# A two-layer model on eight cores: early expert loads, placement of empty visits, attention masks as minima, and a split of the weight casts

### What does this kernel compute?

```python
def window_gqa(h, hc, w_qkv, sink, w_o, need_ctx):
    q, k, v = qkv_split(h @ w_qkv)          # 16 query heads, 4 key heads of 64
    qc, kc, vc = qkv_split(hc @ w_qkv)      # 256 context keys
    q = apply_rope(q, ang); k = apply_rope(k, ang)
    ...
    # one block of 128 queries: sink, 256 context keys, 3 blocks of 128 keys
    valid = ((abs(kpos[None, :] - qpos[:, None]) <= 128) & (kpos >= 0)[None, :] & (kpos < n)[None, :])
    s_win = where(valid, qi @ kw, -inf)
    p = softmax(concatenate([s_sink, s_ctx, s_win]))
    return p[ctx] @ vc + p[win] @ vw

def moe(h, w_router, b_router, w_gate, w_up, w_down):
    s = sigmoid(h @ w_router)
    # the best of 4 groups of experts by its two largest s + b, then the two largest in it
    ...
    for e in range(16):                     # gates are zero but for the two
        out += gates[..., e:e + 1] * ((silu(h @ w_gate[e]) * (h @ w_up[e])) @ w_down[e])

def reference(...):
    # layer 0: x += g1 * chunk_gmlp(h); x, ctx += g2 * moe(h2)   (18 tiles of 128 tokens)
    # layer 1: x += g1 * window_gqa(h, hc); x += g2 * moe(h2)    (16 tiles)
    return rmsnorm(x, final_g)
```

### What was edited?

`route` hands out spare visits in two passes in place of one: first one more to each expert, from the second on, that has at most two, in order, while visits are left, then one more to each that has at most three. In `stage_moe` the weight loads of the first five visits are issued as soon as their indices are there, ahead of the tables for the row gathers; so that slot 4 is free for it, the tables' operands move to another region. In attention the mask matmuls are gone: VectorE takes the minimum of the exponentials and a table of 3e38 and 0 after ScalarE, and the products with masked blocks come last in each sum. Of the nine experts' casts in `stage_attend`, three move to `stage_qkv`, a piece of 24 rows of each table in each of the first 16 of its 18 tiles, issued behind the gathers of the tile four ahead.

```diff
@@ -782,9 +782,12 @@
 RING = 6
 YB = 3
 LEAD = RING - 4
+AT_ONCE = 5
 EW = 12288
 GU = 8192
 EARLY_CAST = 7
+MID_CAST = 3
+LATE_CAST = NE - EARLY_CAST - MID_CAST
 CAST_ROWS = EARLY_CAST * 128 // 16
 NO_ROW = 4096
 WALL_OFF = BASE
@@ -884,13 +887,14 @@
     step(e.tensor_tensor(out=Q.cnt[:], in0=tot.unsqueeze(2).to_broadcast([128, NE, 18]),
                          in1=thr.unsqueeze(1).to_broadcast([128, NE, 18]), op=ALU.is_gt), "cnt")
     step(e.tensor_reduce(out=Q.vis[:], in_=Q.cnt[:], axis=AX.X, op=ALU.add), "vis")
-    step(e.tensor_reduce(out=Q.total[:], in_=Q.vis[:], axis=AX.X, op=ALU.add), "total")
-    step(e.scalar_tensor_tensor(out=Q.roomy[:], in0=Q.vis[:], scalar=RUN - 0.5, in1=later, op0=ALU.is_lt, op1=ALU.mult), "roomy")
-    step(e.tensor_tensor(out=Q.cnt[:, :, 0:16], in0=tri, in1=Q.roomy[:].unsqueeze(1).to_broadcast([128, NE, NE]), op=ALU.mult), "roomy_tri")
-    step(e.tensor_reduce(out=Q.base[:], in_=Q.cnt[:, :, 0:16], axis=AX.X, op=ALU.add), "roomy_before")
-    step(e.tensor_scalar(out=Q.base[:], in0=Q.base[:], scalar1=Q.total[:, 0:1], scalar2=nv - 0.5, op0=ALU.add, op1=ALU.is_lt), "spare")
-    step(e.tensor_tensor(out=Q.roomy[:], in0=Q.roomy[:], in1=Q.base[:], op=ALU.mult), "more")
-    step(e.tensor_tensor(out=Q.vis[:], in0=Q.vis[:], in1=Q.roomy[:], op=ALU.add), "filled")
+    for most in (RUN - 2, RUN - 1):
+        step(e.tensor_reduce(out=Q.total[:], in_=Q.vis[:], axis=AX.X, op=ALU.add), ("total", most))
+        step(e.scalar_tensor_tensor(out=Q.roomy[:], in0=Q.vis[:], scalar=most + 0.5, in1=later, op0=ALU.is_lt, op1=ALU.mult), ("roomy", most))
+        step(e.tensor_tensor(out=Q.cnt[:, :, 0:16], in0=tri, in1=Q.roomy[:].unsqueeze(1).to_broadcast([128, NE, NE]), op=ALU.mult), ("roomy_tri", most))
+        step(e.tensor_reduce(out=Q.base[:], in_=Q.cnt[:, :, 0:16], axis=AX.X, op=ALU.add), ("roomy_before", most))
+        step(e.tensor_scalar(out=Q.base[:], in0=Q.base[:], scalar1=Q.total[:, 0:1], scalar2=nv - 0.5, op0=ALU.add, op1=ALU.is_lt), ("spare", most))
+        step(e.tensor_tensor(out=Q.roomy[:], in0=Q.roomy[:], in1=Q.base[:], op=ALU.mult), ("more", most))
+        step(e.tensor_tensor(out=Q.vis[:], in0=Q.vis[:], in1=Q.roomy[:], op=ALU.add), ("filled", most))
     step(e.tensor_tensor(out=Q.cnt[:, :, 0:16], in0=tri, in1=Q.vis[:].unsqueeze(1).to_broadcast([128, NE, NE]), op=ALU.mult), "tri")
     step(e.tensor_reduce(out=Q.base[:], in_=Q.cnt[:, :, 0:16], axis=AX.X, op=ALU.add), "base")
     e.tensor_tensor(out=Q.vis[:], in0=Q.vis[:], in1=Q.base[:], op=ALU.add)
@@ -1033,7 +1037,7 @@
     Q.vm = W.t("vm", [128, NT0, 51], BF16)
     Q.ve = W.t("ve", [128, 51, NE], F32)
     Q.ev, Q.bst, Q.qv, Q.run, Q.slot, Q.tk = (W.t(name, [128, 51], F32) for name in ("ev", "bst", "qv", "run", "slot", "tk"))
-    P = slot_region(4, "pcm")
+    P = Region(nc, R.cur, SM_OFF, "pcm%d" % layer)
     Q.rr = [P.t("rr%d" % i, [128, NT0, 128], BF16) for i in range(2)]
     Q.vv = [P.t("vv%d" % i, [128, T, 2, nv], BF16) for i in range(2)]
     wgu, wdn = (C.wgu, C.wdn) if layer == 1 else (I.wgu[0], I.wdn[0])
@@ -1079,6 +1083,9 @@
             if layer == 1:
                 e.wait_ge(E.w_cast.sem, E.w_cast.at(NE * 128))
             e.wait_ge(E.routed.sem, E.routed.at((layer, "loads")))
+            for v in range(AT_ONCE):
+                load(v, E.w_gu, wgu, 0, GU)
+                down_weights(v)
             e.wait_ge(E.routed.sem, E.routed.at((layer, "tables")))
             for v in range(LEAD):
                 row_load(v)
@@ -1087,8 +1094,9 @@
                     e.wait_ge(E.up_mm.sem, E.up_mm.at((layer, v - S + RUN - 1)))
                 if v + LEAD < nv:
                     row_load(v + LEAD)
-                load(v, E.w_gu, wgu, 0, GU)
-                if v >= 1:
+                if v >= AT_ONCE:
+                    load(v, E.w_gu, wgu, 0, GU)
+                if v > AT_ONCE:
                     down_weights(v - 1)
             down_weights(nv - 1)
 
@@ -1392,6 +1400,8 @@
                 if n + YR < NT0:
                     e.wait_ge(x_add.sem, x_add.at(n))
                     gathers(C, e, y_in, yb, n + YR, YR, n + YR)
+                if n < 16:
+                    cast_rows(C, e, EARLY_CAST * 128 + n * MID_CAST * 8, MID_CAST * 8)
 
         @block.scalar
         def _(e):
@@ -1659,6 +1668,10 @@
     def place(half, bi):
 
         return (bi // 2 * 2 + half, bi % 2 * 256) if bi < 4 else (4, half * 256)
+
+    def masked_blocks(g):
+
+        return [bi for bi, (kc, vt, mi) in enumerate(key_blocks(heads[g][0])) if mi is not None]
 
     def batch_at(i, hk):
 
@@ -1718,8 +1731,7 @@
             e.wait_ge(C.M.w_cast.sem, C.M.w_cast.at(EARLY_CAST * 128))
             first_load(C, e, 1)
             for i in range(16):
-                if EARLY_CAST + i < NE:
-                    cast_rows(C, e, EARLY_CAST * 128 + i * 128, 128)
+                cast_rows(C, e, (EARLY_CAST + MID_CAST) * 128 + i * LATE_CAST * 8, LATE_CAST * 8)
                 e.wait_ge(x_in[i % 6].sem, x_in[i % 6].at(i))
                 e.wait_ge(y_done.sem, y_done.at((i, 1)))
                 x_add.up(e.tensor_tensor(out=xb[i % 6][:], in0=xb[i % 6][:], in1=tmpf[:], op=ALU.add), i)
@@ -1766,20 +1778,12 @@
 
             def scores(g, i, hk, kb):
 
-
                 def product(half, bi):
                     bank, col = place(half, bi)
                     p = slice(half * 64, half * 64 + 64)
-                    kc, vt, mi = kb[bi]
-                    m = e.matmul(C.ps[bank][:, col:col + 256].rearrange("p (c n) -> p c n", c=2), C.kT[p, hk, kc:kc + 128],
-                                 C.qT[p, 2 * hk:2 * hk + 2, i * 128:(i + 1) * 128], start=(mi is None), stop=((half, bi) != (0, 4)))
+                    m = e.matmul(C.ps[bank][:, col:col + 256].rearrange("p (c n) -> p c n", c=2), C.kT[p, hk, kb[bi][0]:kb[bi][0] + 128],
+                                 C.qT[p, 2 * hk:2 * hk + 2, i * 128:(i + 1) * 128], start=True, stop=True)
                     s_part.up(m, (g, half, bi))
-
-                def masked(bank, col, cols, bi):
-
-                    m = e.matmul(C.ps[bank][:, col:col + cols], C.ident_b[:],
-                                 mask4[:, kb[bi][2], 0:cols // 128, :].rearrange("p a b -> p (a b)"), start=True, stop=False)
-                    s_mask.up(m, (g, bank))
 
                 def bank_free(bank):
                     if g >= 1 and bank < nb(g - 1):
@@ -1792,28 +1796,18 @@
                         if bi == 0:
                             bank_free(half)
                         product(half, bi)
-                free, behind = (3, 2) if kb[2][2] is not None else (2, 3)
                 for half in range(2):
                     bank_free(2 + half)
-                    product(half, free)
-                for half in range(2):
-                    if kb[behind][2] is not None:
-                        e.wait_ge(s_part.sem, s_part.at((g, half, free)))
-                        masked(2 + half, place(half, behind)[1], 256, behind)
+                    product(half, 2)
                 if len(kb) == 5:
                     bank_free(4)
-                    masked(4, 0, 512, 4)
-                for half in range(2):
-                    if kb[behind][2] is not None:
-                        e.wait_ge(s_mask.sem, s_mask.at((g, 2 + half)))
-                    product(half, behind)
+                    product(0, 4)
+                product(1, 3)
+                product(0, 3)
                 if len(kb) == 5:
-                    e.wait_ge(s_mask.sem, s_mask.at((g, 4)))
-                    product(0, 4)
                     e.wait_ge(s_part.sem, s_part.at((g, 0, 4)))
                     product(1, 4)
 
-            e.wait_ge(mask_done.sem, mask_done.at(0))
             scores(0, 0, 0, key_blocks(0))
             for g, (i, hk) in enumerate(heads):
                 kb = key_blocks(i)
@@ -1822,13 +1816,16 @@
                 if g >= 1:
                     e.wait_ge(o_done.sem, o_done.at(heads[g - 1]))
                 for slot in range(4):
-                    for bi, (kc, vt, mi) in enumerate(kb):
+                    tops = masked_blocks(g)
+                    todo = [bi for bi in range(len(kb)) if bi not in tops] + tops
+                    for bi in todo:
+                        bank, col = place(slot // 2, bi)
                         if slot % 2 == 0:
-                            e.wait_ge(p_done.sem, p_done.at((g, place(slot // 2, bi)[0])))
-                        bank, col = place(slot // 2, bi)
+                            ev, key = (masked, (g, bi)) if bi in tops else (p_done, (g, bank))
+                            e.wait_ge(ev.sem, ev.at(key))
                         col += slot % 2 * 128
-                        m = e.matmul(C.ps[5][:, slot * 65:(slot + 1) * 65], PT[g % 2][:, bank, col:col + 128], C.v_sb[:, vt, hk, :],
-                                     start=(bi == 0), stop=(bi == len(kb) - 1))
```

(32 more changed lines are left out.)

### What did one profiled run look like?

How to read it: one execution, slowest core, us unless ns; L and a number is a source line. 1 busy time by engine, 2 the same in 40 slices (tenths; PEclk the granted TensorE clock), 3 DMA queues, 4 the chain that set the end, 5 groups by cost and what they waited for, 6 DMA issues and landing times. The chain is left out here.

```text
span 2386.4 us, 36638 instructions; the slowest of 8 cores (2340.3 to 2386.4 us)
## 1 busy us (share of the span) xinstructions
PE 1655.5 (69%) x11104; PEld 930.1 (39%) x11104; DVE 856.5 (36%) x1464; ACT 850.8 (36%) x1429; POOL 664.0 (28%) x627
## 2 busy tenths in 40 slices
PE   2654988889962698867641688688888618999800
PEld 2332555555531344423321566344444314555400
DVE  1011444344356222211111787223233362333258
ACT  2312444444311122222212664465546303333333
POOL 2021100011100433322215761111110105554267
PEclk9786898999975689988875888697777758999955
DMA  9988467776670599999979750999996106889788
GB/s 177 155 146 136 95 143 141 143 140 117 118 168 32 103 201 205 209 194 209 195 190 252 226 174 34 186 134 124 147 145 146 67 19 204 279 264 324 288 268 307
DMA packets 118016, 405.96 MB, mean 170 GB/s; under 512 B 34762, under 2 KB 36554, under 8 KB 107728
## 3 DMA queue, kind: packets, MB, share of 16 engines
q0 software_dynamic: 73200, 252.47, 56.7%
q1 hardware_dynamic: 44640, 151.16, 18.3%
HBM read 785.66 MB, written 145.29 MB: 390 GB/s over the span
## 5 line engine op out<-in xcount | busy, mean ns | idle before, releaser
L1129 PE MATMUL ps<-pc_wall,pcv_hTv 128*128 x1568 | 406.5, 407 | 97.0 <-DMA pc_wall<-wgu,pc_lidx 93.9
L1129 PEld LDWEIGHTS ps<-pc_wall,pcv_hTv 128*128 128x128 bf16 x1568 | 157.6, 103 | 286.3 <-issue 169.4
L1880 ACT ACTIVATE pe_PT<-ps 128x512 bf16<-128x512 f32 x312 | 163.8, 604 | 124.8 <-PE ps L1774 123.9
L1067 POOL DMA_INDIRECT pc_ring<-h2d,pc_gid x98 | 98.3, 1003 | 382.3 <-PE ps L1138 288.8
L1205 ACT ACTIVATE pcv_hTv<-ps 128x1024 bf16<-128x1024 bf16 x98 | 100.3, 1023 | 289.6 <-PE ps L1138 289.6
L1129 PE MATMUL ps<-pc_wall,pcv_AT 128*128 x784 | 190.0, 386 | 8.6 <-DMA pc_wall<-wdn,pc_lidx 5.7
L389 POOL DMA_DIRECT2D pb_wa<-ada_w x40 | 22.7, 567 | 516.1 <-PE ps L436 352.8
L1211 ACT ACTIVATE pcv_sg<-ps 128x512 bf16<-128x512 f32 x98 | 58.5, 597 | 299.2 <-PE ps L1129 299.1
L519 PE MATMUL ps<-pb_wout,pb_prodT 128*128 128x512 bf16 x576 | 138.3, 402 | 17.3 <-DVE pb_tmp L700 17.3
L485 PE MATMUL ps<-pb_hTg,pb_win 128*128 128x256 bf16 x1152 | 136.2, 281 | 18.5 <-DMA pb_win<-a_w_in 11.3
L488 PE MATMUL ps<-pb_win,pb_hTg 128*128 128x512 bf16 x576 | 134.8, 396 | 12.4 <-DMA pb_win<-a_w_in 12.4
(11 more groups left out here) (259 smaller groups left out, 2736.8 us busy)
## 6 DMA issues: line engine op xcount, KB each, us to landing
yd<-pcu_ysb SPq DMA_DIRECT2D x66, 512.0 KB
pb_wa<-ada_w POOLq DMA_DIRECT2D x40, 512.0 KB, 8.1
wgu_bf<-wgu POOLq DMA_DIRECT2D x9, 2048.0 KB, 100.4
yd<-pcv_ysb SPq DMA_DIRECT2D x32, 512.0 KB, 10.9
wgu_bf<-wgu POOLq DMA_DIRECT2D x16, 896.0 KB, 14.0
xd<-pb_xr SPq DMA_DIRECT2D x18, 512.0 KB, 7.1
pd_xb<-xd SPq DMA_DIRECT2D x18, 512.0 KB, 5.9
wdn_bf<-wdn POOLq DMA_DIRECT2D x9, 1024.0 KB, 111.3
```

Source lines behind the costliest of these rows:

```text
L1067: E.rows_in[v % RING].landed(e.indirect_dma_start(out=ring[:, v % RING, :], out_offset=None, in_=C.h2d, in_offset=bass.IndirectOffsetOnAxi ...
L1129: return e.add_instruction(mybir.InstMatmult(name=nc.get_next_instruction_name(), engine=mybir.EngineType.PE, ins=[rhs, e.lower_ap(lhsT, f ...
L1880: p_done.up(e.activation(out=PT[g % 2][:, bank, :], in_=C.ps[bank][:, :], func=AF.Exp, scale=0.125), (g, bank))
```

### What were the times without the change?

| what | us |
|---|---|
| time, median of 3 runs | 2379.34 |
| the profiled execution, time | 2388.01 |
| its slowest core, span | 2386.4 |
| spans of the eight cores | 2340.3 to 2386.4 |
| PE busy, share of the span | 1655.5 (69%) |
| DVE busy | 856.5 (36%) |
| ACT busy | 850.8 (36%) |
| POOL busy | 664.0 (28%) |
| weights of layer 0 loaded by visit, first and last issue | 792.4, 1211.4 |
| weights of layer 1 loaded by visit, first and last issue | 1974.1, 2239.6 |

### Faster or slower?

The kernel now needs 1.1% less time.

The changed kernel takes 2373.29 us (median of 16 runs), the kernel before 2393.74 us in 16 runs on the same chips; the ratio is 0.989 with a 95% interval of 0.9855 to 0.9925. By that ratio it is about 1.1% faster, some 26 us; the two medians, over all 16 runs each, lie 20 us apart.

What follows compares the result with a forecast made beforehand. It took layer 0's experts as DMA-bound, and TensorE as busiest in attention and busy throughout layer 1's experts. Terms -12 - 1 - 14 + 3 - 1 + 2.5, about -22 us, gave 2357 us, range 2325 to 2383.

Steps and rivals of the forecast that it cites:

- Attention, predicted -15 us with the lighter casts: Attention: moving masks from TensorE to VectorE minima keeps 14 us of gain, and a third less cast traffic gives 1 us.
- The mask products: Attention: their 18.6 and 18.2 us in 250 us of TensorE make about 55 us over a 405 us stage.
- the price of the minima: Attention: 0.6 us per 512 elements on VectorE, 1.2 us a group, 75 us for all, mostly hidden only at certain times.
- q, k, v, predicted +3 us: q, k, v stage: the casts moved there cost 3 us by contention.
- Layer 0, predicted -13 us: Layer 0's experts: first weight load some 19 us earlier, 12 us of it taken back, plus 1 us for the empty visits.
- Layer 1, predicted +2.5 us: Layer 1's experts: early loads give nothing and the longer routing costs 2.5 us.
- TensorE is busy throughout: Layer 1's experts: they keep TensorE busy all through, so early loads give nothing.
- Where the empty visits stand: Experts: their place changes what TensorE waits for but hardly the bytes, worth 1 us.

### Why the total was right and most of its terms were not

The prediction gave 22 us of gain, and 1.1%, some 26 us, was measured (ratio 0.989, 95% interval 0.9855 to 0.9925). That hit is in good part luck: most of the terms missed, and the misses cancelled. The main cause of the outcome is the removal of the mask products from TensorE in attention: with the masks taken as minima on VectorE and nothing else changed, the kernel took 0.9868 (0.9758 to 0.9979) of the time before, and attention fell from 410.3 to 385.6 us in the mean of the cores. Point by point, in means over the cores:

- **Attention, predicted -15 us with the lighter casts: measured -34** (30.8 in the stage, 3.2 before its first score). The mechanism was right and two terms were mis-sized. The mask products were put at 55 us; the rows that this came from, 36.8 us in 250, would give 60 over the 405 us that the prediction took for the stage, and TensorE's busy time fell by 49. The larger miss is the price of the minima: two of 0.6 us a group, 75 us in all, of which so much was to show that 14 of 55 us remain. A minimum took 417 ns (445 in the kernel with minima only), and with the minima left out attention was only 8.2 us shorter. The 0.6 us came from a row of 2.56 us for 2304 elements, of whose two operands both are repeated along an axis and one is float32; the minima read dense bf16 tiles from SBUF. Here the page "VectorE: DVE Perf Modes" of the Trainium skill, "The perf-mode tier table", has a two-tensor operation on bf16 in SBUF at twice the rate of one on float32, and "What auto-detection actually checks" ties it to 16-bit tensors of step 1. The traces agree: 417 ns for 512 elements, where a product of two 512-element tensors, one of them float32 out of PSUM, took 692 ns.
- **What gave back the rest.** With the minima alone TensorE's busy time fell by 49.3 us and attention by 24.7. Of the difference 8.2 us are the minima. The other 16 are idle time of TensorE that is there without the minima too: its waits for ScalarE's exponentials grew from 18.1 to 37.4 us, and were 40.9 with the minima left out. The granted clock in attention fell as well, from 0.76 to 0.71 on one core, and the products that stayed became longer (the score products 303 ns before, 319 in the whole change). That lies inside the busy time and not in the 16 us; what the lower clock cost in all was not separated.
- **q, k, v, predicted +3 us: measured +19,** and 3 more before its first product. The step that failed is the price of the moved casts, 3 us of contention. The three casts alone made the kernel 0.9% slower, with q, k, v from 182 to 201 us. Of the whole change's 19 us, 14.7 lie in one hole in the first pair of tiles: gathers land late, ScalarE waits for them in its own order, and TensorE's next input stands behind. With the same casts from tile 6 on that hole was gone, yet the stage stayed 12 us longer than without them. Why was not taken apart; the gathers were late there too, with a median of 13.6 us to landing on core 7 (6.5 before). The page "DMA: Bandwidth & Descriptors" of the Trainium skill, "Two DMAs through the same engine are not ordered", says that descriptors in one queue of a DMA engine start in order. The late gathers here fit it, landing 14.5 and 24.1 us after an issue behind a cast. It isn't shown to be the whole cause, since the DMA engines were also full (a share of 1.00 where it had been 0.76), and the transfers of x, which another engine issues, slowed from 5.4 to 9.8 us.
- **Layer 0, predicted -13 us: measured -2.** The loads start some 20 us earlier, as computed. The step that failed is that 12 of these would show, with 7 set aside for rows that queue behind the weights and for the unused part of the gap. In the whole change the expert products themselves took 15 us less from first to last (409.4 against 424.4), but the first of them came 10.3 us later after the tables, since its rows stood behind the weights, and the tables 2.3 us later. With early loads alone layer 0 got 4.5 to 8.4 us shorter.
- **Layer 1, predicted +2.5 us: measured -7.** The step that failed is "TensorE is busy throughout", which is nearly so on the slowest core (3.1 us of waits for weights) and not on others: core 4 had five such waits, 12.3 us in all, and the mean is 7.5. Both parts that the prediction gave nothing here helped. Early loads alone made the first seven visits of the layer 7 us shorter (50.2 to 43.1) and the layer 4 to 8 us shorter than in the kernels that load as before.
- **Where the empty visits stand, predicted -1 us in layer 0 and nothing in layer 1.** In layer 0 two passes alone showed no difference. In layer 1 they end TensorE's waits for weights: these were 4.1 to 7.5 us in the mean of the cores in every kernel with one pass, early loads alone included, and at most 0.7 us on any core compared in the three kernels with two. On cores 4 to 7 layer 1 took 335.0 us with two passes alone, against 340.5 to 358.5 with one, its longer routing of 2.8 us included. Over all eight cores that routing takes most of it back, and what it gives the slowest core stays open.

TensorE's waits for weights in layer 1 on core 4, before, and the whole of its waits there from the first expert product on, after:

```profile
PE ps L1129 <- DMA pc_wall<-wgu_bf,pc_lidx: 12.3, 5, 4.3
```

```profile
PE ps L1146 <- ACT pcv_hTv L1213: 1.3, 1, 1.3
PE ps L1137 <- DVE pcv_AT L1252: 1.3, 1, 1.3
PE ps L1137 <- issue: 0.2, 1, 0.2
```

The total came out because misses cancelled: attention gave 19 us and layer 1 10 us more than forecast, and q, k, v and layer 0 took back 16 and 11, the start of q, k, v another 3. Between the two profiled executions the mean of the cores moved by 15.7 us, or 22.6 without a first stage that the change does not touch.

### What carries over to other kernels?

Price work that is taken off an engine by what its removal uncovers: 49 us less on the busiest engine gave 25, since ScalarE's exponentials, with 0.6 us a bank, came next. Take the price of an operation from a row of the same types and the same layout. Do not put bulk transfers beside the gathers that feed the start of a stage, even four tiles ahead: an engine that takes its work in order turns one late gather into a stall of everything behind it. And read a stage on all cores before calling it free of waits.

### What did the runs show of the hardware?

Two VectorE operations on two tensors differed in their price per element: 417 to 445 ns for 512 dense bf16 elements from SBUF, 2.56 us for 2304 with operands that are repeated along an axis, one of them float32. How much is due to the type and how much to the layout was not separated. TensorE's granted clock in attention went down when TensorE had less to do: on one core 0.76 with the mask products, busy 332.57 of 421.00 us, and 0.71 without them, busy 282.27 of 387.70. A gather of 512 KB took a median of 7.0 us to land before the change (core 3) and 14.5 us after it (core 7), with cast pieces issued between the gathers and the DMA engines full.
